# Both 128x128 transposes of a chunk moved from TensorE to transposing DMAs, with some weights staged as bf16 in DRAM

### Which function is being tuned?

```python
def mixer(u, ...):
    proj = u @ w_in                                   # D_MODEL = 1024
    gb, gc, hv, z, xbc, dt_raw = split(proj)
    cv = causal_dwconv3(gc * hv)
    y_conv = group_rms_norm(gb * cv, conv_norm_w, 16)
    xbc_c = silu(causal_dwconv4(xbc) + ssm_conv_b)
    xs, bm, cm = split(xbc_c)                         # 16 heads of 64, 2 groups, state 128
    y, new_state = ssd_chunked(xs, dt, a, bm, cm, s0) # chunks of 128 tokens
    y = (y + D * xs) * silu(z)
    y_ssm = group_rms_norm(y, ssm_norm_w, 2)
    return concat([y_conv, y_ssm]) @ w_out
x = layer_norm(ALPHA * x + (1 + g1) * mixer(x * (1 + sc1) + sh1))
v = x * (1 + sc2) + sh2
x = layer_norm(ALPHA * x + (1 + g2) * (relu(v @ w_up) ** 2 @ w_down))
```

### Which lines change?

`xT`, `yT` and ScalarE's copies of them go away. SyncE issues eight transposing DMAs of 128x128 bf16 for each block of x (a chunk ahead) and eight for each block of y. `xTb` and its neighbours shift by a few words. Five blocks of `w_out` and three of `w_up` are first cast to bf16 scratch in DRAM by GpSimd's queue during the loop, and loaded from there later. The samples' readouts start one output block later, and the first out-projection product goes ahead of `po(15, 0)`.

```diff
+NTR = 8
+    w_outb_d = dtmp("w_outb", [5, 128, 2048], BF16)
+    w_upb_d = dtmp("w_upb", [3, 128, 2048], BF16)
+        xt_in = lambda c: (d_xt[c % 2], 16 * NTR * (c // 2 + 1))
+        yt_in = lambda n: (d_yt[n % 2], 16 * NTR * (n // 2 + 1))
...
-            def xT(c):
-                if c == 0:
-                    pe.wait_ge(silu, 24)
-                pe.wait_ge(a_bt, c + 1)
-                pe.wait_ge(a_cbs, c + 1)
-                pe.wait_ge(v_mod, c + 1)
-                for kx in range(8):
-                    last = pe.transpose(out=pbb[0][:, kx * 128:(kx + 1) * 128], in_=YSv[:, kx, c * 128:(c + 1) * 128], identity=identb[:])
-                last.then_inc(p_xT, 1)
-
-            def yT(n):
-                pe.wait_ge(v_yn, 2 * n + 2)
-                pe.wait_ge(*((a_xt, n + 3) if n <= 13 else (a_ym, n)))
-                for kx in range(8):
-                    last = pe.transpose(out=pbb[0][:, kx * 128:(kx + 1) * 128], in_=yn[:, kx * 128:(kx + 1) * 128], identity=identb[:])
-                last.then_inc(p_yT, 1)
...
+                if kd == 0:
+                    pe.wait_ge(*yt_in(4 * p + 2))
+                    pe.wait_ge(*yt_in(4 * p + 3))
...
+            o_main(0, 0)
             po(15, 0)
-            o_main(0, 0)
...
             def a_sqn_of(n, g):
                 if n >= 1 and g == 0:
-                    act.wait_ge(p_yT, n)
+                    act.wait_ge(*yt_in(n - 1))
...
-            def a_ym_of(n):
-                act.wait_ge(p_yT, n + 1)
-                A(YSv[:, :, n * 128:(n + 1) * 128], pbb[0].rearrange("p (k t) -> p k t", t=128)).then_inc(a_ym, 1)
...
-                A(xTb[c % 2], pbb[0]).then_inc(a_xt, 1)
...
-                dve.wait_ge(a_xt, c + 1)
+                dve.wait_ge(*xt_in(c))
...
-            RN = [0] * 10 + [4, 4, 10, 4, 4, 4] + [12, 5, 5, 5, 12, 5, 5, 5] + [10, 4, 4, 4, 10, 6, 6, 0]
+            RN = [0] * 11 + [6, 10, 6, 4, 4] + [12, 5, 5, 5, 12, 5, 5, 5] + [10, 4, 4, 4, 10, 6, 6, 0]
...
+                if 2 <= c < 7:
+                    load(w_outb_d[c - 2], w_out_d[c + 1], d_wob[c - 2])
+                if 7 <= c < 10:
+                    load(w_upb_d[c - 7], w_up_d[c - 7], d_wub[c - 7])
...
             for kd in range(3, 8):
-                load(wo[kd], w_out_d[kd], d_f[3 + kd])
+                pool.wait_ge(d_wob[kd - 3], 16)
+                load(wo[kd], w_outb_d[kd - 3], d_f[3 + kd])
...
+                if n < 3:
+                    pool.wait_ge(d_wub[n], 16)
+                    load(fslot(n), w_upb_d[i], f_ok(n)[0])
...
+            def turn_x(c):
+                if c >= 2:
+                    sp.wait_ge(p_y, 2 * c - 2)
+                    sp.wait_ge(v_xw, c - 1)
+                for k in range(8):
+                    sp.dma_start(out=xTb[c % 2][:, k * 128:(k + 1) * 128], in_=YSv[:, k, c * 128:(c + 1) * 128], transpose=True).then_inc(d_xt[c % 2], 16)
+
+            def turn_y(n):
+                sp.wait_ge(v_yn, 2 * n + 2)
+                for k in range(8):
+                    sp.dma_start(out=YSv[:, k, n * 128:(n + 1) * 128], in_=yn[:, k * 128:(k + 1) * 128], transpose=True).then_inc(d_yt[n % 2], 16)
+
             sp.wait_ge(d_seg, 64)
+            sp.wait_ge(silu, 24)
+            turn_x(0)
             for c in range(17):
                 if c < 15:
                     load_segL(c + 1)
...
                 if c < 15:
                     load_segR(c + 1, 0)
+                if c >= 2:
+                    turn_y(c - 2)
+                if c < 15:
                     load_segR(c + 1, 1)
+                    turn_x(c + 1)
...
-            sp.wait_ge(p_yT, 16)
+            turn_y(15)
+            sp.wait_ge(*yt_in(14))
+            sp.wait_ge(*yt_in(15))
             go(Xt[2].rearrange("p k t -> p (k t)"), x_d[2], d_xin[2])
```

More of the change, by code:

```diff
@@ L140, in build_program @@
         d_wz = [sem(f"d_wz{i}") for i in range(2)]
+        d_wob = [sem(f"d_wob{i}") for i in range(5)]
+        d_wub = [sem(f"d_wub{i}") for i in range(3)]
+        d_xt = [sem(f"d_xt{i}") for i in range(2)]
+        d_yt = [sem(f"d_yt{i}") for i in range(2)]
+        xt_in = lambda c: (d_xt[c % 2], 16 * NTR * (c // 2 + 1))
+        yt_in = lambda n: (d_yt[n % 2], 16 * NTR * (n // 2 + 1))
         d_vec, u_pl, pre0 = sem("d_vec"), sem("u_pl"), sem("pre0")
@@ L158, in build_program @@
         v_smp, a_smp, p_smp = sem("v_smp"), sem("a_smp"), sem("p_smp")
[L159 to L162, removed]
+        p_g, p_h, p_b, p_q, p_po, p_cbt, p_ad, p_sg, p_y, p_st = (
+            sem(n) for n in ("p_g", "p_h", "p_b", "p_q", "p_po", "p_cbt", "p_ad", "p_sg", "p_y", "p_st"))
+        a_gcs, a_bt, a_cbs, a_cB, a_exp, a_rsc, a_sqn, a_rs, a_sqc, a_sbf = (
+            sem(n) for n in ("a_gcs", "a_bt", "a_cbs", "a_cB", "a_exp", "a_rsc", "a_sqn", "a_rs", "a_sqc", "a_sbf"))
         v_tA, v_pf, v_cA, v_mod, v_gb, v_yn, v_out, v_ya, v_sa, v_xw = (
@@ L202, in build_program @@
         sqb = [wb(4612 + i * 256, 512) for i in range(2)]
-        xTb = [wb(5124 + i * 512, 1024) for i in range(2)]
-        Sst, Sbf = wf(6148, 1024), wb(7172, 1024)
-        Btok = [wb(7684 + i * 128, 256) for i in range(2)]
+        xTb = [wb(5128 + i * 512, 1024) for i in range(2)]
+        Sst, Sbf = wf(6152, 1024), wb(7176, 1024)
+        Btok = [wb(7688 + i * 128, 256) for i in range(2)]
         segR = [wb(8208 + i * 512, 1024) for i in range(2)]
@@ L213, in build_program @@
         yn = wb(15888, 1024)
-        CBs = [wf(7940, 256), wf(17168, 256)]
+        CBs = [wf(7944, 256), wf(17168, 256)]
         old3 = lambda p, i: YSf[:, :].rearrange("p (k t) -> p k t", t=NTOK // 2)[:, :, p * 256 + i * 128:p * 256 + i * 128 + 128]
@@ L449, in y_half @@
                 pe.wait_ge(l_m, 4 * m + 2 * g + 2)
-                pe.wait_ge(a_xt, m + 1)
+                pe.wait_ge(*xt_in(m))
                 M = Mh[(2 * m + g) % 3]
@@ L472, in cbt @@
                     pe.wait_ge(pre_ok, 24)
-                elif c < 3:
-                    pe.wait_ge(a_xt, c)
-                else:
-                    pe.wait_ge(a_ym, c - 2)
+                else:
+                    pe.wait_ge(a_bt, c)
+                    pe.wait_ge(a_cbs, c)
+                    pe.wait_ge(v_mod, c)
                 for g in range(2):
@@ L539, in pe_program @@
                     st(m, 0)
-                xT(c)
                 h_unit(b)
@@ L546, in pe_program @@
                 seg(c, 3)
-                if c >= 2:
-                    yT(c - 2)
                 if c >= 1:
@@ L576, in pe_program @@
             st(15, 1)
-            yT(14)
             for kd in range(3, 6):
                 o_main(0, kd)
-            yT(15)
             o_main(0, 6)
@@ L588, in ln_mean @@
                 pe.wait_ge(l_acc, 7 * p + 7)
-                pe.wait_ge(*((v_ce, 8 * p) if p else (a_ym, 16)))
+                pe.wait_ge(*((v_ce, 8 * p) if p else (v_mod, 16)))
+                if p == 0:
+                    pe.wait_ge(a_bt, 16)
+                    pe.wait_ge(a_cbs, 16)
                 mm(pe, pb[0], [(ones, lsum)]).then_inc(p_mu, 1)
@@ L948, in act_program @@
                 a_exp_of(c, 3)
-                if c >= 2:
-                    a_ym_of(c - 2)
                 a_rsq_of(a)
@@ L961, in act_program @@
             a_rs_of(14)
-            a_ym_of(14)
             act.wait_ge(v_smp, 10)
@@ L967, in act_program @@
             a_rs_of(15)
-            a_ym_of(15)
             act.wait_ge(p_smp, 1)
@@ L1280, in y_norm @@
                 else:
-                    dve.wait_ge(p_yT, n)
+                    dve.wait_ge(*yt_in(n - 1))
                 stt(half(yn, g), half(tA[n % 2], g), small[:, 2 + g:3 + g], half(snw, g), ALU.mult, ALU.mult).then_inc(v_yn, 1)
@@ L1663, in load_ffn @@
                 w, i = FBLK[n]
-                load(fslot(n), (w_down_d if w else w_up_d)[i], f_ok(n)[0])
+                if n < 3:
+                    pool.wait_ge(d_wub[n], 16)
+                    load(fslot(n), w_upb_d[i], f_ok(n)[0])
+                else:
+                    load(fslot(n), (w_down_d if w else w_up_d)[i], f_ok(n)[0])
             def sum1(p, kd):
```

### What did one profiled run look like?

The page is one execution under the profiler, slowest core; times in us unless marked ns, Lnnn a source line. Parts: engine busy times, 40 slices in busy tenths (PEclk is TensorE's granted clock), DMA queues, the critical chain, the costliest instruction groups (busy, mean ns, idle before and its releaser), DMA issues.

```text
span 1119.4 us, 21206 instructions; the slowest of 8 cores (1113.7 to 1119.4 us)
## 1 busy us (share of the span) xinstructions
PE 1031.3 (92%) x6728; PEld 536.2 (48%) x6728; DVE 693.1 (62%) x1225; ACT 498.3 (45%) x851; POOL 473.9 (42%) x420
## 2 busy tenths in 40 slices
PE   1389999999999999988699999999999999999993
PEld 1135454445454554544244547555555555554561
DVE  0176955578888888863699764454445444445765
ACT  1176966667777777730333552013201310123455
POOL 2151110156676676643277641444444440012432
PEclk9998999999999999999899999999999999999996
DMA  9995343335353355289864093366666642200113
GB/s 147 245 224 102 127 101 102 95 79 97 78 105 67 81 107 88 68 159 255 181 206 106 4 151 90 78 125 120 123 123 123 123 97 38 39 4 1 76 76 150
DMA packets 93850, 122.03 MB, mean 109 GB/s; under 512 B 9824, under 2 KB 71392, under 8 KB 92208
## 3 DMA queue, kind: packets, MB, share of 16 engines
q0 software_dynamic: 18032, 45.33, 26.2%
q1 hardware_dynamic: 75712, 75.37, 23.4%
HBM read 139.43 MB, written 26.83 MB: 149 GB/s over the span
## 4 chain that ended last, share of the span: by engine, by line
PE 78%; DMA 8%; issue 4%; DVE 4%; ACT 3%; POOL 1%; DVEq 0%; ACTq 0%; SPq 0%; POOLq 0%
PE PS L36 70%; DVE s_W L1093 2%; DMA s_W<-sts 2%; DMA s_RG<-w_xbc 2%; PE PS L503 2%; PE PS L502 2%; DMA s_YS<-x 2%; DMA ncs<-s_W 2%; DMA s_RG<-w_ada 2%; ACT s_W L716 1%; ACT s_U L716 1%; PE PS L457 1%; PE PS L677 1%; PE PS L454 1%; PE PS L512 1%
## 5 line engine op out<-in xcount | busy, mean ns | idle before, releaser
L36 PE MATMUL PS<-s_U,s_RG 128*128 128x512 bf16 (+1 forms) x1424 | 272.6, 338 | 5.6 <-DVE s_U L1090 4.1
L716 ACT ACTIVATE s_W<-PS 128x512 f32<-128x512 f32 (+5 forms) x288 | 165.2, 612 | 165.6 <-PE PS L36 121.5
L1534 POOL TENSOR_TENSOR s_W<-s_W 128x512 bf16<-128x512 f32 (+2 forms) x112 | 164.4, 1486 | 104.9 <-ACT s_W L716 97.0
L36 PE MATMUL PS<-s_YC,s_U 128*128 128x512 bf16 (+3 forms) x911 | 190.8, 346 | 7.1 <-ACT s_W L716 4.0
L1093 DVE SCALAR_TENSOR_TENSOR s_W<-PS,s_mod,s_W 128x512 f32<-128x512 f32 (+3 forms) x192 | 124.9, 659 | 115.5 <-PE PS L36 101.2
L1093 DVE SCALAR_TENSOR_TENSOR s_W<-s_W,s_vecs 128x1024 f32<-128x1024 f32 (+1 forms) x136 | 147.3, 1087 | 50.9 <-ACT s_W L716 42.2
L36 PEld LDWEIGHTS PS<-s_U,s_RG 128*128 128x128 bf16 x1424 | 115.5, 98 | 128.1 <-issue 9.8
L36 PE MATMUL PS<-s_YS,s_U 128*128 128x512 bf16 (+3 forms) x872 | 154.9, 333 | 1.9 <-DVE s_YS L1085 1.9
L716 ACT ACTIVATE s_BC<-PS 128x512 f32<-128x512 f32 (+3 forms) x81 | 41.3, 510 | 228.6 <-PE PS L36 223.4
L36 PE MATMUL PS<-s_YS,s_RG 128*128 128x512 bf16 (+3 forms) x792 | 138.3, 331 | 0.0
L36 PEld LDWEIGHTS PS<-s_YC,s_U 128*128 128x128 bf16 x911 | 85.1, 98 | 87.6 <-issue 13.1
(11 more groups left out here) (186 smaller groups left out, 1152.2 us busy)
## 6 DMA issues: line engine op xcount, KB each, us to landing
s_RG<-w_ada POOLq DMA_DIRECT2D x24, 512.0 KB, 5.6
s_W<-x SPq DMA_DIRECT2D x5, 2048.0 KB, 15.7
zd<-s_W SPq DMA_DIRECT2D x32, 256.0 KB, 2.3
s_W<-zd SPq DMA_DIRECT2D x32, 256.0 KB, 3.7
s_RG<-w_cv POOLq DMA_DIRECT2D x24, 256.0 KB, 6.8
s_YS<-sts SPq DMA_DIRECT2D x12, 512.0 KB, 6.8
yT<-s_W SPq DMA_DIRECT2D x3, 2048.0 KB, 6.7
s_RG<-sts SPq DMA_DIRECT2D x11, 512.0 KB, 8.9
```

The costliest lines, as they stand in the source:

```text
L36: last = pe.matmul(out, lhsT=l, rhs=m, start=(i == 0), stop=(i == len(pairs) - 1))
L716: A = lambda out, in_, func=AF.Copy, **kw: act.activation(out=out, in_=in_, func=func, **kw)
L1534: return pool.tensor_tensor(out=out, in0=in0, in1=in1, op=op)
```

### How fast was the old version?

| | us |
|---|---|
| median of 3 runs | 1124.34 (1122.88 to 1124.66) |
| profiled execution, its own time | 1121.55 |
| its span on the slowest core | 1119.4 (cores 1113.7 to 1119.4) |
| TensorE busy | 1031.3 (92%) |
| VectorE busy | 693.1 (62%) |
| ScalarE busy | 498.3 (45%) |
| GpSimd busy | 473.9 (42%) |
| DMA: GpSimd's queue, share of 16 engines | 26.2%, 45.33 MB |
| DMA: SyncE's queue, share of 16 engines | 23.4%, 75.37 MB |

### What did the forecast say?

It took TensorE to bound the chunk loop: 1124.3 - 14.1 (transposes gone) - 5 (out-projection idle given back) + 2 (last y transpose in the crowded queue) = 1107 us, range 1094 to 1140, faster 0.62.

### Faster or slower?

New time over old: 1.104, so slower.

The changed kernel takes 1242.43 us (median of 4 runs) against 1124.04 us, a ratio of 1.104 (95% interval 1.102 to 1.106): 118 us slower.

The account below looks back on a forecast made before the run.

Parts of the forecast that it names:

- TensorE sets the pace of the loop: Chunk loop: TensorE, busy 100.00 of 100 us against VectorE's 85.38, sets the pace; a chunk lasts about 16.7 us.
- Thirty-two groups of transposes leave TensorE: Chunk loop: groups of eight transposes at 0.44 us each leave TensorE, which sets the end; 14.1 us saved.
- Sixteen transposing DMAs mostly fit into a chunk: Chunk loop, one queue: sixteen must fit in 16.7 us, mostly do, with some us given back beside weight loads.
- y's eight land within the 7.9 us they have: Chunk loop: y's eight DMAs mostly land within 7.9 us, between VectorE ending yn and ScalarE writing it again.
- The opposite case: Chunk loop: one transposing DMA holds its queue much over 1 us; at 1.25 us, near 1198 us; slower given 0.32.
- The last y transpose: After the loop: it waits in the same crowded queue and takes back some of the gain, 2 us.
- The bf16 scratch gives 5 us back: Out-projection: bf16 scratch halves what five loads read and moves that to the loop; 5 of 11.5 us idle saved.

Follow-up runs that it names:

- the plain copies and the short trip: Changed kernel with plain copies for its transposing DMAs and ScalarE's unused Square output moved from yn to two other buffers: 1127.80 us, ratio 1.004.

### Why was the prediction wrong?

The measured time, 1242.4 us against 1124.0, has one main cause. Each of the 256 transposing DMAs of 128x128 bf16 holds SyncE's queue for 1.23 us (median). Sixteen a chunk, with five small loads, fill the queue for at least 23.7 us where a chunk took 17.0 before, and the loop grows from 265.2 to 372.9 us. The number that shows it: with plain copies of the same blocks, same count, order and waits, which hold the queue for 0.61 us each, the kernel took 1139.2 us, 103 us less. Against the kernel with both transposes back on TensorE (1113.3 us) the move cost 129 us; the other 26 are what the path through the queue costs with plain copies too.

- TensorE sets the pace of the loop, at 16.7 us a chunk. True before (busy 100 of 100 us), with 17.0 us a chunk; it was the reason why a new stream longer than that would cost in full. After, it is busy 70.
- Thirty-two groups of transposes leave TensorE and give 14.1 us. They left, but the gain never came. Even with plain copies and ScalarE's wait for y's landing taken away, the loop took 270.5 to 276.2 us on the eight cores against 265.2. VectorE was then busy 98 of 100 us, and TensorE waited 14.5 us for it.
- Sixteen transposing DMAs mostly fit into a chunk, and y's eight land within the 7.9 us they have. This is the step that failed. It had no row behind it: the page before holds no transposing DMA. Measured, eight issues alone take 10 to 12 us (once 13.5), and the median DMA of a y block lands 4.5 us after its issue. ScalarE waited for y in eleven chunks, and both blocks together were longer than a chunk.
- The opposite case, a slower kernel because each DMA holds the queue for over 1 us, was named with the right mechanism and nearly the right price (1.25 us each, 1198 us), but given 0.32. Its own terms, 5 us a chunk sixteen times on 1124.3, make 1204 us, or 1199 with the 5 us given to the scratch. Its size was short by 44 us. It took the chunk as 21.7 us; the mean over twelve chunks of core 0 was (588.22 - 289.47) / 12 = 24.9 us. Of these the sixteen issues took 21.5, not 20, the small loads 2.3, and 1.2 passed between issues, part of it while the queue waited for VectorE to end y. The longest issue (2.61 us, at 261.70) stands beside weight loads that GpSimd had issued from 259.76 on, with the DMA engines at 0.95.
- The last y transpose, which waits in the same queue, was given 2 us. From the last segment matmul (the last chunk's) to the end the changed kernel takes 644.2 us on core 0, the one with both transposes on TensorE 631.0: 13 us.
- The bf16 scratch gives 5 us back. Right in kind, under-sized: with both transposes back on TensorE and the scratch, the later readouts and the new order kept, the kernel took 1113.3 us, 10.7 less than before, and the loop, which carries the casts, was no longer. Which of the three gave how much wasn't separated; TensorE's busy time between 500 and 546 us rose from 34.53 to 45.60 us as the DMA share fell from 0.94 to 0.81.

Two smaller costs lie under the main one; even with plain copies, at half the queue's time, the kernel stayed 1.4% slower than before. x alone by transposing DMAs took 1137.9 us: the queue has time in the mean, but its burst of 11 us stands ahead of the segment rows that TensorE needs next, and TensorE's waits for them, 21.1 us, are most of the 24.4 us by which the slowest core's loop grew. y alone took 1175.4 us: ten us of issues, 4 of landing, and some 7 of ScalarE and VectorE work close a ring through one buffer, in which y can't be written again until the copy out of it has landed: 21.3 us for a chunk of 17.0. In the full change this ring is hidden behind the full queue: with ScalarE's part of it taken away the kernel still took 1232.5 us.

The Trainium skill, "Advanced Engine Details and Errata", section "X-Bar Transpose (TRN2)", says that on this chip transposing DMAs are as fast as regular ones. For the queue that issues them this case measures otherwise, 1.23 us against 0.61 for the same block, and the measurement decides. In the time from issue to landing there is no such difference (y's blocks 4.5 us in the median against 5.4 for plain copies).

### What carries over to other kernels?

Before work is moved to a DMA queue, multiply: issues per iteration times the time that one holds the queue, beside the iteration's length; bytes and the DMA engines' share (0.60 here) say nothing of it, and a term with no row behind it is to be measured alone first. Then look at the order in the queue (what small, urgent load comes behind the burst) and at the ring (issues, landing and the work until the buffer is free again), since each can be longer than the iteration while the mean load is not. No run here changed the order in the queue, used a second queue, or turned more than one block with one DMA, so what any of these would save is open. When a change bundles two ideas, try each alone: here the half that seemed a side matter, the bf16 scratch with its small reorderings, was worth 10.7 us.

### What did the runs show of the hardware?

- A transposing DMA of one 128x128 bf16 block held SyncE's queue for 1.09 us at least, 1.23 in the median and up to 2.6; a plain copy of the same block 0.46, 0.61 and 2.4. The quickest landed 2.2 and 1.8 us after their issue.
- VectorE's product of two bf16 operands in SBUF (128x1024) took 1.22 us where it started before GpSimd's next tensor operation, and 2.55 or more where it started after, in the rows compared here. Two timelines, first with both transposes on TensorE, then with the plain copies and the short trip:

```profile
398.85 1.22 DVE L1097 TENSOR_TENSOR s_W<-s_W 128x1024 bf16<-128x1024 bf16 x1
399.12 5.18 POOL L1546 TENSOR_TENSOR s_W<-s_W 128x1024 f32<-128x1024 f32 x3 [0.32 <-ACT s_W L728]
```

```profile
411.92 1.90 POOL L1521 TENSOR_TENSOR s_W<-s_W 128x1024 f32<-128x1024 f32 x1 [0.81 <-ACT s_W L709]
412.35 2.56 DVE L1072 TENSOR_TENSOR s_W<-s_W 128x1024 bf16<-128x1024 bf16 x1
```

  In the second GpSimd's operation ends at 413.82 and VectorE's at 414.91, 1.09 us later. Two products took 5.76 us. The kernel before shows the same: the product at 415.66, 0.10 us after GpSimd's operation, took 2.88 us, and the other twelve between 260 and 480 us took 1.22. So a shift of a fraction of a microsecond in who starts first is worth over a microsecond of VectorE a chunk. The Trainium skill, "SBUF — State Buffer", section "SBUF: two separate sides", says that a VectorE operation with two SBUF inputs and a GpSimd operation that reads SBUF contend for one pair of ports under an exclusive lock, held for the whole instruction by whichever starts first; these rows agree.
- TensorE's granted clock was 1.00 in the loop while it was busy 100 of 100 us, and 0.83 where it was busy 70 with gaps. As the queue set the chunk there, this isn't told apart as a cost.
